# Weight loads of the attention stage, issued from ScalarE's queue in place of SyncE's

**Trace summary.** One profiled execution on the slowest core, in us unless ns is written; L12 is line 12 of the kernel. 1 busy time (PEld: TensorE's weight loads), 2 busy tenths in 40 slices (PEclk: granted clock), 3 DMA queues, 4 the chain that ended last, 5 costly groups with the idle time before them and its releaser, 6 DMA issues.

```text
span 2182.2 us, 36537 instructions; the slowest of 8 cores (2172.9 to 2182.2 us)
## 1 busy us (share of the span) xinstructions
PE 1999.0 (92%) x9428; PEld 897.0 (41%) x9428; DVE 1559.0 (71%) x2140; ACT 874.1 (40%) x1631; POOL 1021.4 (47%) x1200
## 2 busy tenths in 40 slices
PE   6999999999999999999999977889896877989896
PEld 2444444544444444444444432334342323334343
DVE  4777355873568735676456899999757999989666
ACT  3342033420334203432043654545444655556442
POOL 3231002310023100321002887888867899899861
PEclk9999999999999999999999998999998998989998
DMA  7689554995548945589455887888765787789774
GB/s 149 152 126 135 73 82 78 135 125 76 89 84 132 129 67 88 89 124 129 63 83 111 160 168 140 160 165 174 151 162 116 158 164 145 152 164 193 157 201 144
DMA packets 360309, 283.29 MB, mean 130 GB/s; under 512 B 306352, under 2 KB 308656, under 8 KB 358832
## 3 DMA queue, kind: packets, MB, share of 16 engines
q1 hardware_dynamic: 330112, 166.97, 35.3%
q0 software_dynamic: 30000, 113.98, 34.9%
HBM read 313.06 MB, written 33.55 MB: 159 GB/s over the span
## 4 chain that ended last, share of the span: by engine, by line
PE 66%; DVE 12%; issue 8%; POOL 5%; DMA 4%; ACT 3%; SPq 1%; DVEq 0%; POOLq 0%; ACTq 0%
PE ps L770 9%; PE ps L811 9%; PE ps L805 9%; PE ps L829 9%; PE ps L957 6%; PE ps L842 5%; PE ps L919 3%; PE ps L986 3%; DVE BP L1374 3%; POOL HTO L1576 3%; PE ps L972 2%; PE ps L939 2%; DVE BP L1378 2%; PE ps L863 2%; DMA AT_ALL<-MISC 2%
## 5 line engine op out<-in xcount | busy, mean ns | idle before, releaser
L1576 POOL TENSOR_TENSOR HTO<-BP 128x512 bf16<-128x512 f32 (+1 forms) x480 | 428.0, 908 | 128.3 <-DVE BP L1371 82.6
L1457 POOL DMA_DIRECT2D RING<-wts x172 | 94.2, 549 | 792.9 <-PE ps L811 209.0
L1133 ACT ACTIVATE ps<-ps 128x512 f32<-128x512 f32 (+3 forms) x640 | 319.1, 520 | 285.4 <-PE ps L919 282.6
L1374 DVE TENSOR_TENSOR_SCAN BP<-ps,BP,CST 128x512 f32<-128x512 f32 x256 | 313.4, 1266 | 24.6 <-POOL HTO L1576 18.1
L919 PE MATMUL ps<-XK,MISC 128*128 128x512 bf16 (+3 forms) x640 | 208.6, 358 | 94.6 <-DVE BP L1374 55.7
L957 PE MATMUL ps<-HTA,RING 128*128 128x512 bf16 x1024 | 266.0, 396 | 6.5 <-DVE HTA L1204 5.4
L1371 DVE TENSOR_TENSOR_SCAN BP<-ps,CST 128x512 f32<-128x512 f32 (+3 forms) x256 | 195.4, 805 | 61.3 <-ACT ps L1133 57.9
L829 PE MATMUL ps<-XK,RING 128*128 128x512 bf16 x1024 | 223.0, 379 | 3.0 <-DVE XK L1314 2.6
L939 PE MATMUL ps<-AT_ALL,GV 128*128 128x512 bf16 (+3 forms) x640 | 160.0, 366 | 31.6 <-DMA AT_ALL<-MISC 16.6
L1485 POOL TENSOR_TENSOR SQQ<-SQQ 128x512 f32<-128x512 f32 x105 | 135.3, 1289 | 95.7 <-ACT SQQ L1055 94.5
L1106 ACT ACTIVATE SI<-ps 128x512 f32<-128x512 f32 x64 | 38.2, 597 | 328.2 <-PE ps L842 326.4
(11 more groups left out here) (126 smaller groups left out, 3257.2 us busy)
## 6 DMA issues: line engine op xcount, KB each, us to landing
RING<-wts POOLq DMA_DIRECT2D x140, 512.0 KB, 7.0
RING<-wb SPq DMA_DIRECT2D x104, 512.0 KB, 4.4
wb<-wts POOLq DMA_DIRECT2D x48, 512.0 KB, 11.0
RING<-wb SPq DMA_DIRECT2D x61, 320.0 KB, 3.8
RING<-wts POOLq DMA_DIRECT2D x32, 320.0 KB, 4.3
y<-H SPq DMA_DIRECT2D x32, 256.0 KB, 2.6
AT_ALL<-HTO SPq DMA_TRANSPOSE x288, 3.2
H<-x SPq DMA_DIRECT2D x8, 512.0 KB, 16.6
```

Source lines behind the costliest of these rows:

```text
L1133: act.activation(out=z, in_=z, func=AF.Sigmoid, scale=-float(SCALE)).then_inc(*done("sn_made", u))
L1374: dve.tensor_tensor_scan(out=P3[:, ii, 0:512][:, ::-1], data0=PS[u % Z_RING][:, :], data1=MASK, initial=P3[:, ii, 512:513], op0=ALU.mult, ...
L1576: pool.tensor_tensor(out=AA[u % (2 * AA_PAIRS)][:, c0:], in0=before, in1=left, op=ALU.subtract).then_inc(*done("a_made", u))
```

**Starting point.**

| what | value |
|---|---|
| time, median of 3 | 2187.24 us (2186.98 to 2187.72) |
| the profiled execution | 2183.27 us, its span 2182.2 us |
| busy, share of the span | PE 92%, DVE 71%, POOL 47%, ACT 40% |
| chain that ended last | PE 66%, DVE 12%, issue 8%, POOL 5%, DMA 4%, ACT 3%, SPq 1% |
| a stretch of the attention (1850 to 1950 us) | PE 86%, DVE 94%, POOL 92%, ACT 58% busy |
| transposes | 384 halves, 3.2 to 3.3 us from issue to landing (median); the longest piece on the chain 7.30 us, at 1972.92 us |
| loads of 512 KB from the bf16 copy | 104, 4.4 us to landing (median) |

**Task.**

```python
for i in range(DEPTH):                      # DEPTH = 4, N_A = 2
    hn = rmsnorm(h, norm_g[i])
    if i < N_A:
        mix = gmlp_mixer(hn, ...)           # w_in 1024 x 6144, w_out 2048 x 1024
    else:
        if k_sh is None:
            kv = rmsnorm(h, kv_norm_g) @ w_kv
            k_sh, v_sh = jnp.split(kv, 2, axis=-1)
        q, gate = jnp.split(hn @ b_w_in[j], 2, axis=-1)
        o = stick_breaking(q, k_sh, v_sh)   # 8 heads of 128
        mix = (o * jax.nn.silu(gate)) @ b_w_out[j]
    h = h + mix
    h = h + jax.nn.sigmoid(h @ ple_gate_w[i]) * (p[i] @ ple_w[i])
return rmsnorm(h, final_g)

# stick_breaking, causal, in log space:
# A[t,s] = sigmoid(z_ts) * prod_{s<j<t} (1 - sigmoid(z_tj));  out = A @ v
```

**Change tried.** The weight loads of the attention, but for the first four, become operations of ScalarE. In the schedule's model a slot now comes free when ScalarE's operation that reads the unit's last product ends (`last_copy_of`); for the embedding's units (PL) that is the sigmoid of the next tile. The nominal issue is 0.65 us in place of 0.5. The first four loads stay on SyncE under a semaphore of their own. `released` is moved and its text is the same.

```diff
+def last_copy_of(w):
+
+    name, b, i = w
+    return {"QG": ("gsig", b, i), "BO": ("cast", b, 2 * i + 1), "PL": ("esig", b, i + 1), "LK": ("lkc", 0, 2 * i + 1),
+            "LV": ("lvc", i // 2, 7)}[name]
...
-        op(("load",) + w, "SP", 0.5, ("load",) + keys[i - 1] if i else None, lag=LANDED, rank=-1.0)
+        op(("load",) + w, "SP" if i < NS else "ACT", 0.65, ("load",) + keys[i - 1] if i else None, lag=LANDED, rank=-1.0)
...
+    frees_slot = {last_copy_of(w): [] for w in keys}
+    for w in keys:
+        frees_slot[last_copy_of(w)].append(w)
...
-            if left[w] == 0 and slot_of[w] < NS:
-                slots[slot_of[w]] = end[k] + 1.0
+            if left[w] == 0 and slot_of[w] < NS and last_copy_of(w) not in ops:
+                slots[slot_of[w]] = end[k] + 2.0
+        for w in frees_slot.get(k, ()):
+            if slot_of[w] < NS:
+                assert left[w] == 0
+                slots[slot_of[w]] = end[k]
...
-    for x in order["SP"]:
+    for x in order["SP"] + order["ACT"]:
...
+    def ring_of(key):
+
+        return "ring" if key[1] == "a" else "first" if ("load",) + key in order["SP"] else "bring"
...
-            pe.wait_ge(*at(f"ring{slot_of[key]}" if key[1] == "a" else f"bring{slot_of[key]}", key))
+            pe.wait_ge(*at(ring_of(key) + str(slot_of[key]), key))
...
+        def load(w):
+            if w["before"] is not None:
+                act.wait_ge(*released(w["before"]))
+            i, n = w["unit"] - widx["WK"], 1280 if w["key"][0] == "PL" else 2048
+            act.dma_start(out=slot_ap[w["slot"]][:, 0:n], in_=wb_d[i * 128:(i + 1) * 128, 0:n]) \
+                .then_inc(*done(f"bring{w['slot']}", w["key"], by=16))
+
+        def load_unit(*key):
+            load(load_of[key])
+
+        act.wait_ge(*at("wb", n_wb - 1))
+        does = {"load": load_unit, "lkc": keys_out, "lvc": values_out, "keep": keep, "qcopy": queries, "gsig": gate_sigmoid, "esig": embed_sigmoid, "cast": cast, "sq": square}
...
-                .then_inc(*done(f"bring{w['slot']}", w["key"], by=16))
+                .then_inc(*done(f"first{w['slot']}", w["key"], by=16))
```

More of the change, by code:

```diff
@@ L711, in gain_of, with released @@
         return VEC[:, o:o + 8]
+    def released(key):
+        if key[1] == "a":
+            name, _, p, i = key
+            if name == "WV":
+                return at("v_acc", p, i // 2, 7)
+            if name == "WUG":
+                return at("ga_acc", p, i, 1)
+            if name == "WO":
+                return at("out_acc", p, i, 1)
+            if name == "PL":
+                return at("pin_acc", p, i, 1)
+            if name == "WK":
+                return at("k_acc", p, 2 * i + 1, 1 if p == 4 else 0)
+            return at("vv_acc", p, i // 2, 7)
+        name, b, i = key
+        if name == "LK":
+            return at("k_acc", 5, 2 * i + 1, 1)
+        if name == "LV":
+            return at("vv_acc", 5, i // 2, 7)
+        if name == "HTB":
+            return at("bgate_acc", b, i)
+        if name == "QG":
+            return at("g_acc", b, i)
+        if name == "BO":
+            return at("bout_acc", b, 2 * i + 1)
+        return at("bpin_acc", b, i)
     def tensor_program():
@@ L1161, in cast @@
                 .then_inc(*done("bcast_made", b, d))
-        does = {"lkc": keys_out, "lvc": values_out, "keep": keep, "qcopy": queries, "gsig": gate_sigmoid, "esig": embed_sigmoid, "cast": cast, "sq": square}
+        def load(w):
[8 more added lines that the diff above has]
+        does = {"load": load_unit, "lkc": keys_out, "lvc": values_out, "keep": keep, "qcopy": queries, "gsig": gate_sigmoid, "esig": embed_sigmoid, "cast": cast, "sq": square}
         for x in order["ACT"]:
@@ L1416, in vector_program @@
             does[x[0]](*x[1:])
[L1419 to L1445, removed]
     def gpsimd_program():
```

**Outcome.** Slower: a run takes 1.6% more time than it did.

The changed kernel takes 2221.32 us (median of 4; 2215.14 to 2230.18) against 2187.48 us: the ratio is 1.016, with an interval of 1.014 to 1.0181. It is 34 us slower. The profiled execution took 2215.14 us, its slowest core 2214.1 us.

The account below looks back on a forecast made before the run. Only the attention, about 1,000 us, could move, with no engine alone the limit and a chain of waits mostly through TensorE. 2187 - 13 (waits and queue time saved) + 6 (sigmoids delayed) = 2180 us, 2160 to 2203 in 8 of 10 cases.

Parts of the forecast that it names:

- the new order can move the time either way by several us: Attention, work order from the schedule: it can move either way by several us; the sum has no term for it.
- a third to a half of TensorE's waits for transposes would go: Attention: TensorE waited 28.5 us for transposes, with loads in the same SyncE queue; a third to a half of these waits goes.
- the 13 us that the sum took off: Attention: part of the waits for transposes plus a few us of SyncE's queue time on the chain, 13 us saved.
- the issues on ScalarE cost 6 us: Starts of heads: one load issue in fourteen, 12 in all, stands in front of a needed sigmoid; 6 us lost.
- loads which start later cost nothing, as TensorE hadn't waited for one: Attention's weight loads: they start a little later, at the copy instead of the matmul; TensorE had no wait before.
- the strongest way to the other side is sigmoids delayed by ScalarE's issues, to 2201 us: Attention: one issue in three delays a sigmoid, 27 us for the 164, against 13 saved: 2201 us; slower had chance 0.33.

**Why the prediction was wrong.**

**The main cause.** The changed kernel is 34 us slower (2221.32 us against 2187.48 us), and the larger part comes from the schedule on the host, which orders the work of every engine. With nothing changed but its rule for when a weight slot comes free (later than before: "late slots"), the loads staying on SyncE, a core took 18.8 us more on average, of the 27.2 us that the full change cost. The smaller part, 12.9 us, comes from the second DMA queue, measured with the old order kept and only the loads moved to ScalarE. The two sum to 31.7 us, 4.5 us over the full change, so the order's share is 14.3 us (27.2 - 12.9) or more. Late slots with the loads on SyncE make TensorE wait 8.3 us for weights, and the full change only 2.1 us, which may be the difference.

**That the new order can move the time either way by several us.** This was the step that failed most. The prediction put the new order at nothing in its sum, as if it were noise with mean zero, though the schedule computes a length, and its length grew from 1044.8 to 1064.8 us with the change. With the late slots alone it was 1058.8 us (14.0 more) and the chip lost 18.8 us per core; with the loads only modelled on ScalarE it was 1054.5 us (9.7 more) and the chip lost 6.6 us. With the whole new order and the loads on SyncE the model said 20.0 us and the chip 19.9 us, or 22.2 over all comparable executions; that the two are so near is partly luck, as 6.7 us of the chip's are waits for weights behind SyncE's queue. The model isn't exact and knows nothing of what transfers do to each other, but its sign and the stages were right: in stage 3 and the last stage, the fourth and the eighth, it put 6.0 and 6.6 us, and the chip lost 8.1 and 9.8 us. In the model most of the 20.0 us are late weights, TensorE's waits for which grow from 1.3 to 15.5 us: a slot that comes free later makes its next load later, the matmuls that need it are put off, and so is what stands behind them. On the chip the full change's last product of the values begins 99.4 us after the last stage's start and not 92.0 us, and the output projection's last product 108.9 and not 98.8 us. With the late slots alone they begin at 99.9 and 109.5 us (means of the six cores whose records are complete). From the latter to the end all three kernels take 39 us. Which single exchange in the order carries the loss on the chip wasn't traced.

**That a third to a half of TensorE's waits for transposes would go.** This was the larger part of the 13 us that the sum took off, and it failed too: the waits rose, from 25.7 to 38.8 us per core. The prediction looked at what held transposes back from being issued, the loads and their waits on slots in the same queue. Both went, but a transpose had been issued only 0.41 us on average after its data was ready, and this fell to 0.31 us. It didn't look at what the transposes meet in flight. On one queue no load was issued in the first 1.2 us of a transpose. On two, 132 had a load within 0.7 us behind them and took 5.37 us, where one without a load near takes 3.1 us; the mean flight went from 3.53 to 4.01 us. With the old order and the loads on ScalarE these waits are 37.6 us, with the new order and the loads on SyncE 21.7 us, so in total it's the queue and not the order that makes them grow. By stage the order moves them: in the fourth stage they are 0.5 us before and 6.7 us with the new order alone. The Trainium skill says in "DMA: Bandwidth & Descriptors", under "Queues, rings and completion order", that each DMA engine takes turns between the queues that have work, a packet at a time. The flights here agree with that. The same page, under "Issuing engines are not separate DMA queues", says that issuing from several engines only saves time of the issuing sequencer, which is what was saved here, some 82 us of SyncE's queue (164 loads of 0.50 us); that queue is 1% of the chain both before and after, so little of it was on the path.

**That the issues on ScalarE cost 6 us.** VectorE's waits for ScalarE rose by 3.1 us per core with the full change and by 3.5 us with the loads alone. Each issue took 0.33 us and not 0.50 us. The term was about twice what the waits show; most issues did fall into slack.

**That loads which start later cost nothing, as TensorE hadn't waited for one.** With the full change it waited 2.1 us per core, against 0.3 us: small on the chip itself (with the same late slots and the loads queued behind transposes it was 6.7 and 8.3 us). But the schedule counted them: in its model TensorE waits 15.5 us for weights with the change and 1.3 before, and it put the work in the order that followed. So this step and the one on the order are the same miss.

**That the strongest way to the other side is sigmoids delayed by ScalarE's issues, to 2201 us.** The kernel went further, to 2221 us, and by other causes; the waits for sigmoids rose by only 3.1 us.

**What to carry to other kernels.**

When a change goes through a schedule that is computed on the host, compute its length with both codes first and put the difference into the sum: here it was 20.0 us, beside 27.2 us lost per core on the chip. What such a model leaves out is the queue, for which it said 0 us and the chip 12.9 us. Before moving transfers to another queue, ask what they will meet in flight: a queue in order also keeps big loads off the small, urgent transfers between them. And a long flight on the chain is worth what remains when it is shortened: with one flight cut from 15.4 to 3.8 us the end gained 2.2 us, for the next transposes were nearly as late and the order had put the work around them later.

**What the hardware showed that was not expected.**

Transfers of 16 bytes in each of 128 rows, 164 of them with 0.35 MB in all, issued on a second queue, lengthened the transposes' mean flight from 3.53 to 4.42 us. The same number of loads with 73 MB moved to that queue lengthened it to 3.97 us. Both queues had 23616 packets, so bytes alone don't set the delay; the two aren't quite alike, as beside the tiny transfers SyncE's queue still carried its own loads. The Trainium skill's page "DMA: Bandwidth & Descriptors" says under "Specifications" that below 512 bytes a transfer is done as a read, a change and a write, which would make the tiny ones dear; no run here tells this from other costs of small rows.

When five loads from ScalarE's queue and a transpose from SyncE's were issued within 2.5 us at the end (core 3), the data moved at 204 to 270 GB/s at first and then trickled at 41 and 13 GB/s for some 8 us, while the last transpose was still waited for. The transpose took 18.9 us, and four of the loads 13.3 to 16.9 us each. With nearly the same transfers on one queue the data moved at 269 and 320 GB/s, the transposes took 3.4 to 4.6 us and the loads 4.7 to 5.7 us. So at this place both sides lost by the second queue; why the data slowed to 13 GB/s is open.
